# Seven-product scheme: VectorE takes the third sum out of its bank ahead of the low half of S1

### What is the reference?

```python
def _swiglu(x, w13, w2):
    h = x @ w13
    g, u = jnp.split(h, 2, axis=-1)
    return (jax.nn.silu(g) * u) @ w2

...
    for i in range(DEPTH):
        ...
        x = _layer_norm(ALPHA * x + h, ln1_g[i], ln1_b[i])
        x = _layer_norm(ALPHA * x + _swiglu(x, ffn_w13[i], ffn_w2[i]), ln2_g[i], ln2_b[i])
```

### What was edited?

In the loop over the chunks, VectorE's `make_u3_c22(p - 1)` (L1410 and L1412: wait for S3 of the chunk before, take u3 out of bank Y, make c22) is moved ahead of `form_low(p, G_S1)` (the low half of S1, an L1395 of 128x512). Nothing else is changed.

```diff
@@ -1452,8 +1452,8 @@
             make_u2(0)
             for p in range(1, SEVENS):
                 form_low(p, G_A1)
+                make_u3_c22(p - 1)
                 form_low(p, G_S1)
-                make_u3_c22(p - 1)
                 form_low(p, G_S23)
                 make_c21(p - 1)
                 form_low(p, G_A22)
```

### Where does the old version spend its time?

The page is one execution under the profiler, slowest core; times in us unless marked ns, Lnnn a source line. Parts: engine busy times, 40 slices in busy tenths (PEclk is TensorE's granted clock), DMA queues, the critical chain, the costliest instruction groups (busy, mean ns, idle before and its releaser), DMA issues.

```text
span 2187.2 us, 34709 instructions
## 1 busy us (share of the span) xinstructions
PE 2153.1 (98%) x13192; PEld 1891.8 (86%) x13192; DVE 1515.6 (69%) x2037; ACT 887.5 (41%) x1554; POOL 538.5 (25%) x370
## 2 busy tenths in 40 slices
PE   9999999999999999999999999999999999999998
PEld 7777899998888988999888899988887778999887
DVE  3787688963479977898534789943538867889434
ACT  3455444442233423444322444432325554444322
POOL 0000255620030003565200356500000003565000
PEclk9999999999999999999999999999999999999999
DMA  6211323333333022334431333342232113333421
GB/s 212 68 58 48 104 80 109 105 116 106 106 96 97 1 76 78 88 107 115 156 96 53 102 87 97 101 131 96 77 116 68 52 61 100 87 97 99 133 96 58
DMA packets 256744, 204.33 MB, mean 93 GB/s; under 512 B 6256, under 2 KB 235760, under 8 KB 256608
## 3 DMA queue, kind: packets, MB, share of 16 engines
q1 hardware_dynamic: 252976, 189.42, 29.0%
q0 software_dynamic: 3632, 13.02, 1.9%
HBM read 200.32 MB, written 2.10 MB: 93 GB/s over the span
## 4 chain that ended last, share of the span: by engine, by line
PE 91%; DVE 5%; issue 2%; ACT 1%; DMA 1%; SPq 0%; POOL 0%; DVEq 0%; POOLq 0%; ACTq 0%
PE ps L1485 18%; PE ps L1487 18%; PE ps L1486 18%; PE ps L1564 10%; PE ps L1565 9%; PE ps L1566 9%; DVE hid L1263 3%; PE ps L1779 2%; PE ps L1802 1%; PE ps L1610 1%; PE ps L1791 1%; PE ps L1782 1%; PE ps L1930 0%; PE ps L2025 0%; DVE x_nat L1026 0%
## 5 line engine op out<-in xcount | busy, mean ns | idle before, releaser
L967 DVE TENSOR_TENSOR w_lo<-raw,w_hi 128x1024 fp32r<-128x1024 f32 x212 | 278.5, 1322 | 343.2 <-ACT w_hi L586 342.4
L586 ACT ACTIVATE w_hi<-raw 128x1024 fp32r<-128x1024 f32 x212 | 220.5, 1055 | 423.9 <-PE ps L1487 372.0
L1395 DVE TENSOR_TENSOR w_lo<-raw,w_hi 128x512 fp32r<-128x512 f32 (+1 forms) x256 | 297.0, 1170 | 43.9 <-ACT w_hi L652 43.7
L1485 PE MATMUL ps<-w_hi,a_hi 128*128 128x512 f32 x832 | 325.9, 392 | 0.3 <-DVE w_lo L967 0.2
L1487 PE MATMUL ps<-w_hi,a_lo 128*128 128x512 f32 x832 | 323.9, 389 | 0.0
L1486 PE MATMUL ps<-w_lo,a_hi 128*128 128x512 f32 x832 | 323.8, 389 | 0.0
L1564 PE MATMUL ps<-t_hi,w_hi 128*128 128x256 f32 x1024 | 293.5, 287 | 4.9 <-DVE over_lo L1404 0.9
L1485 PE MATMUL ps<-xT_hi,w_hi 128*128 128x512 f32 (+1 forms) x760 | 292.6, 385 | 4.9 <-issue 3.7
L1565 PE MATMUL ps<-t_lo,w_hi 128*128 128x256 f32 x1024 | 289.6, 283 | 0.0
L1566 PE MATMUL ps<-t_hi,w_lo 128*128 128x256 f32 x1024 | 289.5, 283 | 0.0
L1487 PE MATMUL ps<-xT_hi,w_lo 128*128 128x512 f32 (+1 forms) x760 | 285.6, 376 | 0.0
(11 more groups left out here) (170 smaller groups left out, 4151.2 us busy)
## 6 DMA issues: line engine op xcount, KB each, us to landing
raw<-in_w SPq DMA_DIRECT2D x264, 512.0 KB, 4.0
raw<-in_wqkv SPq DMA_DIRECT2D x48, 512.0 KB, 3.9
raw<-in_pw SPq DMA_DIRECT2D x24, 512.0 KB, 4.1
raw<-in_wo SPq DMA_DIRECT2D x16, 512.0 KB, 3.7
ln_gb<-in_g POOLq DMA_DIRECT2D x8, 512.0 KB, 4.5
ln_gb<-in_b POOLq DMA_DIRECT2D x8, 512.0 KB, 5.8
x_nat<-in_x SPq DMA_DIRECT2D x4, 512.0 KB, 6.1
out<-x_nat SPq DMA_DIRECT2D x3, 512.0 KB, 2.6
```

The lines of the kernel that those rows point to most:

```text
L586: nc.scalar.activation(weight_hi(u), raw[:, r, :], ACT.Copy).then_inc(w_hi_done, 1)
L967: nc.vector.tensor_tensor(weight_lo(u), raw[:, r, :], weight_hi(u).bitcast(f32), ALU.subtract).then_inc(w_lo_done, 1)
L1395: nc.vector.tensor_tensor(to, src, hi.bitcast(f32), ALU.subtract).then_inc(form_lo[g], 1)
L1485: nc.tensor.matmul(dst, lhs[0], rhs[0], start=start, stop=False, skip_group_check=check)
```

### How long did it take before?

| what | before |
|---|---|
| median of 3 runs | 2188.87 us (2188.75 to 2191.24) |
| the profiled execution, its own time | 2189.42 us |
| its span in the profile | 2187.2 us |
| PE busy (share of the span) | 2153.1 us (98%) |
| PEld busy | 1891.8 us (86%) |
| DVE busy | 1515.6 us (69%) |
| ACT busy | 887.5 us (41%) |
| POOL busy | 538.5 us (25%) |
| chain that ended last | PE 91%, DVE 5%, issue 2%, ACT 1%, DMA 1% |

### Faster or slower?

Faster: a run takes 0.55% less time than it did.

| what | before | after |
|---|---|---|
| median | 2189.2 us of 4 runs (2188.75 to 2191.24) | 2177.44 us of 4 runs (2175.8 to 2179.18) |
| ratio to before, 95% interval | | 0.9945 (0.9927 to 0.9962) |
| the profiled execution, its own time | 2189.42 us | 2179.18 us |
| its span in the profile | 2187.2 us | 2177.0 us |
| DVE busy | 1515.6 us | 1464.4 us |

The kernel became faster by 11.8 us, 0.55%. The page's costliest groups, after, show the row that answers to the earlier trace rows, and beside it the low halves of A11/A12, S1, A22 and S4 (columns: busy us, mean ns of one, then idle us before it and what ended it).

A forecast was written before the change was run, and what follows sets the result against it. TensorE was taken to bound the seven products, with only its small holes to win. About 6 us won less some 2 us for later u2 left 4 us, so 2185 us, 8 times in 10 between 2177 and 2194 us.

The forecast's parts named there:

- the ceiling of the gain: Seven products: TensorE's idle time ahead of weight loads, 12.0 us over 64 chunks, is the most to win.
- About half of the holes: Ahead of product A22: half of TensorE's holes come from a late u3; with u3 first, about 6 us go.
- The low half of S1 moves into the stretch between u3 and u2: On VectorE: 0.6 us when short, 1.76 us when slow, now falls before the next u2; chunks with slack absorb it.
- packed chunks: Chunks where VectorE has no slack to absorb the moved low half of S1, so u2 comes late; some 2 us lost.
- some 2 us of the gain are given back: Taken off the forecast gain for chunks without slack on VectorE, in which u2 comes later.
- The sum: Whole kernel: about 6 us of holes won less some 2 us for later u2 leaves 4 us of gain, 2185 us.
- The way to the slower side: VectorE packed in most chunks, u2 about 0.2 us later in half of them: about 2195 us; slower by over 0.2%: 0.22.

### Why was the prediction right, and where it was not?

In what follows the low half of S1 is the part of the block sum S1 that its high half leaves over, made by VectorE for product S1; u2 is VectorE's sum after product S2, for which S3 waits, and u3 the sum after S3 that the change moves forward, for which product A22 waits. The fourth sum is the last of the four that GpSimd makes for each chunk. A hole is idle time of TensorE ahead of a weight load in the seven half-size products that make up a chunk.

The main cause of the gain of 11.8 us: in 28 of 60 chunks GpSimd's fourth sum began just ahead of the low half of S1 on VectorE, which then took 1.74 to 1.76 us instead of 0.68 to 0.70, and the change took the two apart. With it VectorE's 192 low halves of 128x512 in the seven products became shorter by 54.1 us together (28.9 us of it in S1, the rest in A22 and S4, which then met less of GpSimd's other sums), and the holes in TensorE's work fell from 12.0 to 1.2 us. With the order of before, and the fourth sum only held back until the low half of S1 was done, the kernel took 2175.01 us; with the order of before and the fourth sum cut to 8 of its 512 columns, 2174.56 us: the new order is not needed. With the new order and the sum made to overlap the low half, it took 2224.1 us, and 2175.37 us once the sum so delayed was cut to 8 columns: the new order is not enough.

Point by point:

- *TensorE bounds the stage, and its holes of 12.0 us are the ceiling of the gain.* The first half held: the stretches of the seven products became 13.5 us shorter as the holes closed. The ceiling was set too low: each of the 41 holes costs 0.07 us more than the idle time that it shows. With the old order and the fourth sum cut to 8 columns, where no hole is left, these stretches took 667.2 us against 682.4, so the holes cost 15.2 us, and the kernel was 14.9 us faster than the one before.
- *About half of the holes come from a u3 that stands behind a slow low half of S1, and go once u3 is first.* The mechanism is there, and the share was larger: 28 of 41 holes, 8.0 of 12.0 us, two thirds. All of them went.
- *The low half of S1 moves into the stretch between u3 and u2 with the length that it had, up to 1.76 us, makes u2 late in packed chunks, and some 2 us of the gain are given back.* This step failed, in its sign. The holes behind u2 did not grow, they fell from 4.0 to 1.0 us. The prediction let the operation carry its slow length along; that was 0.69 us of work and about a microsecond in which GpSimd stood in its way. At its new place, in the trace of after, it starts 0.29 us after the end of that sum (929.75 against 929.46) and takes 0.68 us, so the stretch between u3 and u2 had to take in the short length only.
- *The sum.* 6 us of won holes less 2 us given back made 4 us and 2185 us. With the measured terms it is 8.0 us behind u3 plus 3.0 us behind u2, and 2.4 us more for what 34 holes cost beyond their idle time. The gain of 11.8 us is nearly three times the 4 us. That the time fell in the forecast range of 2177 to 2194 us was in part luck: its median of 2177.4 us lay 0.4 us inside the lower end, and one of the four executions, at 2175.8 us, outside.
- *The way to the slower side, that the low half of S1 delays u2.* It did not happen here, but it is real: with the fourth sum made to overlap the low half in the new order, the kernel took 2224.1 us, and 55 holes stood behind u2, 41.6 us together.

The fast and the slow length of one and the same form, 0.68 and 1.74 us, stood side by side in the trace of before; asking what ran on the other engines in the slow ones would have shown the fourth sum begin 0.1 us ahead of the low half. Two facts of the traces point to what decides it. The low half reads two operands from SBUF and was lengthened wherever the fourth sum began first (28 of 28 chunks before). u3 reads one operand from PSUM: after the change it ran beside a GpSimd sum in 60 of 64 places and took 420 to 424 ns in all of them, against 407 to 422 before. The Trainium skill, page "SBUF — State Buffer", section "Who interferes with whom", says that a VectorE instruction with two SBUF inputs contends with a GpSimd instruction that reads SBUF. It says there that the ports which the two share are an exclusive lock, and that the order of issue decides which of them waits. It also says that a VectorE instruction with at most one SBUF input, outside the modes that use both ports, does not contend with GpSimd. These traces agree, by the numbers just given; that it is the ports, no run here shows.

### What carries over to other kernels?

When one form of an instruction has two lengths in a trace, look at what the other engines do in the long ones before counting the long one as its own cost: where it is a collision, a move in program order can take the length away or bring it back. An instruction that releases work on GpSimd and is followed by a short wait (here 0.16 to 0.19 us) invites that work in; put there the instructions that the other engine did not lengthen, here the sums that read PSUM, and let the sensitive one come after. And price a hole by the delay between starts, not by the idle time alone: 41 holes of 12.0 us idle time cost 15.2 us. And where a reorder gains, undo it and take away the suspected overlap alone: here the reorder gave 2177.4 us, and the old order with the fourth sum held back 2175.0 us.

### What did the hardware show that was not expected?

- Who started first decided who was late, in all 60 chunks before the change. Where VectorE's low half of S1 began first (32 chunks), it took at most 0.70 us and GpSimd's fourth sum 1.68 to 1.81 us; where the sum began first (28 chunks), it took 1.30 us and the low half at least 1.74. After the change all 64 fourth sums took 1287 to 1303 ns.
- A held-up instruction of VectorE counts as busy, not as waiting: with GpSimd's fourth sum made to overlap, VectorE showed 1567.2 us of busy time for the work that took 1464.4 us after the change.
- One collision bred others. With the fourth sum made to overlap the low half of S1 in the new order, about a microsecond more in one operation per chunk used up VectorE's waits, after which its other low halves met GpSimd's remaining sums (A22's rose from 55.1 to 97.9 us). The kernel lost 33 us against the one before the change, where at most the gain of the change had been expected to go.
